# Half-rows of the adaLN weights on another schedule, and the first attention scores ahead of the modulation rows

## Chip, cores and metric

One core of a Trainium2 chip runs the kernel. The metric is the device time of one execution in microseconds (us); lower is better. TensorE does matmuls and transposes, VectorE (DVE), ScalarE (ACT) and GpSimd (POOL) do the elementwise work, and the queue of SyncE (SP) issues nearly all big loads. Every engine works through its own list of instructions in order and waits on semaphores for the others.

## What is computed

One layer of a diffusion backbone, 512 latent tokens and 256 context tokens, width 1024, all float32. Cut to what matters here:

```
sh_a, sc_a, g_a, sh_f, sc_f, g_f = split(silu(c) @ w_ada + b_ada, 6)   # w_ada: 1024 x 6144
hx = rmsnorm(x, g_pre_mix) * (1 + sc_a) + sh_a      # the context likewise, from c_ctx
q, k, v, p = split(hx @ w_in)                       # 4 heads; q1,q2,k1,k2 of 64, v of 128; p: 512 channels
q, k = rope2d(q), rope2d(k)
a  = softmax(q1 k1' / 8) - lam * softmax(q2 k2' / 8)    # 512 queries x 768 keys, per head
y  = concat(rmsnorm(a v) * 0.8, pool_mix(p)) @ w_out
x  = x + g_a * rmsnorm(y, g_post_mix)
h  = rmsnorm(x, g_pre_ffn) * (1 + sc_f) + sh_f
x  = x + g_f * rmsnorm(moe(h), g_post_ffn)          # 64 routed experts, top 8, and one shared
```

`pool_mix` takes four centred means over 2, 4, 8 and 16 tokens, subtracts the channel itself, multiplies each group of 128 channels by a 128x128 matrix (`w_pool`), adds a bias and scales.

## The kernel before

**The modulation vectors.** `w_ada` is used in two parts. Its first 2048 columns (`sh_a`, `sc_a`) are multiplied on TensorE before the input projection, which needs them. The other 4096 columns (`g_a`, `sh_f`, `sc_f`, `g_f`) are needed only after attention, as rows that are the same on all 128 partitions (`arow`, in the tile `rows`). They come in 16 *half-rows*: for each `k` from 0 to 7 a tile `wrow[0]` (columns 2048 to 4095 of `w_ada`) and a tile `wrow[1]` (columns 4096 to 6143), each 128 partitions x 2048, 1 MB. Partition p holds row 8p+k of the matrix. Each half-row is multiplied by silu(c) of its row and added into `part`, 128 x 4096 floats in the tile `ring`:

- `wrow[0]`: one DVE instruction, `add_half_row(k)` (L1238), multiplies and adds; it raises `s_part[0]`.
- `wrow[1]`: ACT multiplies (L618), POOL adds (L504); that raises `s_part[1]`.

There is one buffer for each of the two, so SP (L402) issues `wrow[i]` of k only when `s_part[i]` is at k, in the order i=0, i=1 for each k. After the last, TensorE sums `part` over its partitions: eight matmuls with a matrix of ones, 512 columns each (L904, the *modulation rows*, numbered cc = 0 to 7), and DVE takes each out of PSUM into `rows`, multiplied with a gain row where the reference has one (L1294, L1296, L1298). The three gain rows (`grow`: `g_post_mix`, `g_pre_ffn`, `g_post_ffn`, each broadcast to 128 partitions, 512 KB) are loaded into the space of `wrow[0]` and `wrow[1]`, once both sums are done (L408).

**The input projection** (L888) makes 22 outputs n of 8 accumulating matmuls each, in four PSUM banks in turn: n = 0 to 3 the context's keys, 4 to 7 the queries, 8 to 11 the keys, 12 to 15 the pooling channels, 16 to 21 the values. Output n may start when ACT has emptied the bank of n-4. ACT empties them in order (L605 to L613) and has the multiplies of `wrow[1]` between them, each with a wait for its load. DVE rotates n = 4 to 11 (four instructions, L1246 to L1249; two buffers `raw`, so ACT's copy of n waits for the rotation of n-2) and makes the pooling differences of n = 12 to 15 (L1266 to L1279). `add_half_row` stands between these.

**Behind it on TensorE** come four pooling products (L896), then the modulation rows, then attention: 16 units u (four query tiles x four heads). `scores(u)` (L921) fills three PSUM banks, u even 0 to 2, u odd 3 to 5. For each unit DVE finds the maxima (`score_maxima`, L1357 and L1358), ACT takes exponentials and their sums (L631, two of 128x768, into `e12[u % 3]`), DVE forms the difference of the softmaxes (`difference`, L1364 to L1366), TensorE turns it (L936), ACT copies it (L639) and TensorE multiplies it with the values (`attend`, L943). Banks 6 and 7 (`pp[3]`) hold the turned probabilities and the products. `pp[i]` is the pair of banks 2i and 2i+1. In the list of TensorE `turn_probabilities(k-2)`, `scores(k+1)`, `attend(k-2)` follow each other.

**After attention**: output projection, router, shared expert, then a loop over blocks of 64 token slots, whose expert weights (3 MB each, 64 experts) SP streams into a ring of six buffers. SP issues the shared expert's weights after the last modulation row, and expert 1 to 3 after the last row of `h` is there.

Of the kernel before, what the change touches and what calls it, by code (L numbers as in the profile page):

```python
# [23 lines left out]
P = 128  # L24
D = 1024
# [81 lines left out]
def build(nc, a, hbuf, sums, out):  # L107
    with ExitStack() as ctx:
# [73 lines left out]
        sumB = rows[:, 2064:2064 + TP]  # L182
        wpool = rows[:, 3072:3584].rearrange("p (g e) -> p g e", g=4)

        e12 = [ring[:, c0:c0 + 2 * KEYS].rearrange("p (s n) -> p s n", s=2) for c0 in (6144, 7680, 20480)]
# [93 lines left out]
        s_grow = sem("gain_rows_loaded")  # L279
# [89 lines left out]
        block = ctx.enter_context(nc.Block())  # L369

        NSMALL = 8

        UNITS = NT * HEADS
        OUT_POOL = [(j, n) for j in range(HEADS, KD) for n in range(2)]
# [5 lines left out]
        def _(sp):  # L380
# [9 lines left out]
            sp.wait_ge(s_tp, NC_ + NT)  # L390
            sp.dma_start(wpool, a["w_pool"][0].rearrange("g c e -> c g e")).then_inc(s_wpool, 16)

            sp.wait_ge(s_pz, 1)
            sp.dma_start(part[0:1, :], a["b_ada"][0:1, 2 * D:6 * D]).then_inc(s_brow, 16)

            for k in range(KD):
                for i in range(2):
                    if k == 0:
                        sp.wait_ge(s_ad2, 1)
                    else:  # L400
                        sp.wait_ge(s_part[i], k)
                    sp.dma_start(wrow[i], wada[:, k, 2 * D + 2048 * i:2 * D + 2048 * i + 2048])\  # L402
                      .then_inc(s_wrow[i], 16)

            for i in range(2):
                sp.wait_ge(s_part[i], KD)
            for i, name in enumerate(("g_post_mix", "g_pre_ffn", "g_post_ffn")):
                sp.dma_start(grow[:, i, :], a[name].to_broadcast([P, D])).then_inc(s_grow, 16)  # L408

            sp.wait_ge(s_ip, 22)  # L410
            sp.dma_start(w_out, a["w_out"][0].rearrange("(j p) n -> p j n", p=P)).then_inc(s_wout, 16)
# [155 lines left out]
        def _(act):  # L567
# [33 lines left out]
            for n in range(22):  # L601
                bank = pp[(n % 4) // 2][:, 512 * (n % 2):512 * (n % 2) + 512]
                act.wait_ge(s_ip, n + 1)
                if n < 4:
                    act.copy(kT[:, n, 0:CTX], bank[:, 0:CTX]).then_inc(s_ipe, 1)  # L605
                elif n < 12:
                    if n >= 6:
                        act.wait_ge(s_rope, n - 5)
                    act.copy(raw[:, n % 2, :], bank).then_inc(s_ipe, 1)
                elif n < 16:  # L610
                    act.copy(pT[:, n - 12, :], bank).then_inc(s_ipe, 1)
                else:
                    act.copy(vv[:, n - 16, :], bank).then_inc(s_ipe, 1)  # L613
                if n % 2 == 0 and 4 <= n < 20:

                    k = (n - 4) // 2
                    act.wait_ge(s_wrow[1], 16 * (k + 1))
                    act.activation(wrow[1], wrow[1], ACT.Copy, scale=sc2[:, k, 0:1]).then_inc(s_pmul, 1)  # L618

# [213 lines left out]
        def _(pe):  # L833
# [54 lines left out]
                    last = pe.matmul(o, l, r, start=(k == 0), stop=(k == KD - 1))  # L888
                last.then_inc(s_ip, 1)

            pe.wait_ge(s_wpool, 16)
            pe.wait_ge(s_ipe, 22)
            pe.wait_ge(s_small, 16 * NSMALL)
            for g in range(4):
                pe.wait_ge(s_pd, g + 1)
                pe.matmul(pp[g // 2][:, 512 * (g % 2):512 * (g % 2) + 512], wpool[:, g, :], pT[:, g, :],  # L896
                          start=True, stop=True).then_inc(s_pm, 1)

            for i in range(2):
                pe.wait_ge(s_part[i], KD)  # L900
            for cc in range(8):
                if cc >= 4:
                    pe.wait_ge(s_adre, cc - 3)
                pe.matmul(pp[2 + (cc % 4) // 2][:, 512 * (cc % 2):512 * (cc % 2) + 512], ones,  # L904
                          part[:, 512 * cc:512 * cc + 512], start=True, stop=True).then_inc(s_adr, 1)

            pe.wait_ge(s_rope, 8)
            pe.wait_ge(s_poolout, 4)

            def scores(u):  # L910

                if u == 1:
                    pe.wait_ge(s_adre, 8)
                if u >= 2:
                    pe.wait_ge(s_exp, 2 * (u - 1))
                t, h = divmod(u, HEADS)
                for s, c0, n in ((0, 0, 512), (1, 0, 256), (1, 256, 512), (0, 512, 256)):
                    o0 = 2 * KEYS * (u % 2) + KEYS * s + c0
                    if (s, c0) == (0, 512):
                        pe.wait_ge(s_scs, u + 1)  # L920
                    last = pe.matmul(psum[:, o0:o0 + n], qT[64 * s:64 * s + 64, h, t * P:(t + 1) * P],  # L921
                                     kT[64 * s:64 * s + 64, h, c0:c0 + n], start=True, stop=True)
                    if (s, c0) == (1, 0):
                        last.then_inc(s_scs, 1)
                last.then_inc(s_sc, 1)

            def turn_probabilities(u):

                pe.wait_ge(s_a, u + 1)
                if u:  # L930
                    pe.wait_ge(s_aTe, u)
                for c in (3, 4, 5, 0, 1, 2):
                    if c == 0 and u:
                        pe.wait_ge(s_oe, u)
                    o0 = c // 3 * 512 + c % 3 * P
                    last = pe.transpose(pp[3][:, o0:o0 + P], e12[u % 3][:, 0, c * P:(c + 1) * P], ident)  # L936
                last.then_inc(s_aTp, 1)
# [51 lines left out]
            def logits(t):  # L989
# [5 lines left out]
                    last = pe.matmul(pp[3][:, 0:E], hTt[t][:, k, :], w_r[:, k, :], start=(k == 0), stop=(k == KD - 1))  # L995
                last.then_inc(s_lg, 1)

            scores(0)
            scores(1)
            for k in range(1, UNITS + 2):  # L1000
                if k >= 2:
                    turn_probabilities(k - 2)
# [185 lines left out]
        def _(dve):  # L1188
# [52 lines left out]
            for n in range(4, 12):  # L1241
# [6 lines left out]
                then(dve.tensor_tensor(swp, swp, sin, ALU.mult))  # L1248
                then(dve.tensor_tensor(dst, dst, swp, ALU.add))  # L1249
                dve.sem_inc(s_rope, 1)  # L1250
                if n % 2:
                    add_half_row((n - 5) // 2)

            dve.wait_ge(s_small, 16 * NSMALL)
            for i in range(2):
# [4 lines left out]
            for g, w in enumerate(WINDOWS):  # L1260
# [17 lines left out]
                then(dve.tensor_tensor(cur[:, T - 8:], cur[:, T - 8:], fac[:, 8:16], ALU.mult))  # L1278
                then(dve.scalar_tensor_tensor(p, cur, 1.0 / w, p, ALU.mult, ALU.subtract))  # L1279
                dve.sem_inc(s_pd, 1)  # L1280
                add_half_row(4 + g)
            for g in range(4):
                dve.wait_ge(s_pm, g + 1)
                dve.tensor_scalar(poolT[:, g, :], pp[g // 2][:, 512 * (g % 2):512 * (g % 2) + 512],
                                  bpool[:, g:g + 1], pscale[:, g:g + 1], ALU.add, ALU.mult).then_inc(s_poolout, 1)

            dve.wait_ge(s_grow, 48)
            for cc in range(8):
                dve.wait_ge(s_adr, cc + 1)
                dst = rows[:, 512 * cc:512 * cc + 512]  # L1290
                src = pp[2 + (cc % 4) // 2][:, 512 * (cc % 2):512 * (cc % 2) + 512]
# [295 lines left out]
```

## Time and profile before

| | us |
|---|---|
| time, median of 3 runs | 1070.23 (1065.89 to 1071.05) |
| the profiled execution, its own time | 1070.0 |
| span in its profile, first to last instruction | 1068.2 |
| TensorE busy | 968.1 (91%) |
| DVE busy | 544.5 (51%) |
| ACT busy | 374.0 (35%) |
| POOL busy | 510.8 (48%) |

Times inside the profile count from the start of the span. The stages can be told by line: input projection to about 180 us, attention from 199 to about 280, output projection, router and shared expert to about 405, then the loop over the experts. PEclk is the clock granted to TensorE as a share of full speed (2.4 GHz). "Idle before" says what ended an engine's wait. A matmul of float32 has two records in the profile.

### The profile page before, as it was taken

To read this page: it belongs to the slowest core of one execution; us is meant where nothing else is said; L and a number is where in the kernel's file an instruction comes from. 1 tells how busy PE (TensorE), PEld (TensorE's weight loads), DVE (VectorE), ACT (ScalarE), POOL (GpSimd) and SP (SyncE) were. 2 spreads that over 40 slices of the span, in tenths; PEclk is the share of its full clock that TensorE was granted. 3 is DMA by queue.
4 is the path that set the end of the run, shared out by engine and by line. 5 is a ranking of instruction groups with operands and counts; after the bars stand their busy time and mean duration, and the time that the engine had idled before them with its cause. 6 is when DMAs were issued, how large, how long until landed. Compare 5 with 4: busy or idle time off the path is not lost.

```text
span 1068.2 us, 19583 instructions
## 1 busy us (share of the span) xinstructions
PE 968.1 (91%) x5619; PEld 507.2 (47%) x5620; DVE 544.5 (51%) x835; ACT 374.0 (35%) x821; POOL 510.8 (48%) x349
## 2 busy tenths in 40 slices
PE   4999999799999998979999987999899999999960
PEld 0644444366555564545554543555455545555420
DVE  2345687677157833535454443454445544555335
ACT  4211122277345442323333322333233333333322
POOL 0311334000000015857787765677577777877750
PEclk9999999899999999999999999999899999999985
DMA  9944254900000957999998999999999999999816
GB/s 369 346 162 157 79 196 129 399 15 1 1 39 37 404 221 262 391 398 377 366 364 282 397 397 367 377 363 360 373 364 361 354 366 325 378 379 356 293 11 236
DMA packets 78025, 295.13 MB, mean 276 GB/s; under 512 B 18389, under 2 KB 19105, under 8 KB 58289
## 3 DMA queue, kind: packets, MB, share of 16 engines
q1 hardware_dynamic: 50450, 258.01, 61.6%
q0 software_dynamic: 26128, 34.65, 14.0%
q10 hardware_dynamic: 1424, 2.18, 0.6%
q8 instruction: 11, 0.18, 0.1%
q14 instruction: 12, 0.10, 0.0%
HBM read 280.83 MB, written 36.44 MB: 297 GB/s over the span
## 4 chain that ended last, share of the span: by engine, by line
PE 39%; DMA 37%; DVE 6%; issue 6%; POOL 5%; ACT 3%; SPq 3%; ACTq 1%; POOLq 0%; DVEq 0%
DMA wring<-in_w_e_down 25%; PE psum L1116 13%; DMA ring<-in_w_ada 7%; PE psum L1125 6%; DMA xg<-h_rows,gidx 3%; PE psum L921 3%; PE psum L972 3%; PE psum L1082 3%; PE psum L952 3%; PE psum L943 2%; POOL ring L504 2%; POOL xg L515 2%; DVE heads L1247 1%; SPq L429 1%; PE psum L1059 1%
## 5 line engine op out<-in xcount | busy, mean ns | idle before, releaser
L1116 PE MATMUL psum<-wring,rows 128*64 x1664 | 389.5, 388 | 0.6
L1116 PE MATMUL psum<-cur_g,rows 128*64 128x256 f32 x1664 | 389.7, 388 | 0.0
L515 POOL DMA_INDIRECT xg<-h_rows,gidx x214 | 281.0, 1313 | 168.0 <-issue 102.5
L1116 PEld LDWEIGHTS psum<-wring,rows 128*64 128x64 f32 x1664 | 223.2, 139 | 123.0 <-issue 11.6
L1116 PEld LDWEIGHTS psum<-cur_g,rows 128*64 128x64 f32 x1664 | 223.3, 139 | 0.0
L1521 DVE COPY cur_g<-wring 128x2048 f32 x105 | 130.6, 1244 | 149.0 <-issue 77.3
L1125 PE MATMUL psum<-wring,rows 128*64 x420 | 200.8, 601 | 6.0 <-issue 3.6
L522 POOL DMA_INDIRECT expert_sums<-rows,sidx x107 | 176.8, 1653 | 55.6 <-issue 34.5
L1125 PE MATMUL psum<-cur_d,rows 128*64 128x512 f32 x420 | 200.8, 601 | 0.0
L749 ACT COPY cur_d<-wring 128x1024 f32 x104 | 108.8, 1046 | 170.5 <-PE psum L1125 131.2
L1525 DVE STREAM_TRANSPOSE rows<-xg 128x512 f32<-128x512 f32 x105 | 116.3, 1108 | 62.1 <-DMA xg<-h_rows,gidx 61.6
L888 PE MATMUL psum<-actT,ring 128*128 128x512 f32 (+1 forms) x256 | 96.5, 539 | 1.3 <-DVE actT L1223 1.3
L1125 PEld LDWEIGHTS psum<-wring,rows 128*64 128x64 f32 x420 | 57.7, 138 | 82.9 <-issue 68.5
L531 POOL TENSOR_TENSOR heads<-heads 128x512 f32<-128x512 f32 x4 | 5.1, 1268 | 167.9 <-DVE heads L1347 167.9
L504 POOL TENSOR_TENSOR ring<-ring 128x2048 f32<-128x2048 f32 x8 | 36.8, 4602 | 97.7 <-ACT ring L618 97.7
L1543 DVE COPY rows<-psum 128x128 f32<-128x128 f32 x104 | 30.4, 292 | 98.0 <-PE psum L1132 98.0
L817 ACT ACTIVATE rows<-psum 128x128 f32<-128x128 f32 x104 | 28.8, 277 | 147.0 <-PE psum L1116 147.0
L888 PEld LDWEIGHTS psum<-actT,ring 128*128 128x128 f32 x256 | 48.6, 190 | 48.6 <-issue 46.9
L1132 PEld LDWEIGHTS psum<-cst,rows 128*128 128x128 f32 x105 | 14.7, 140 | 115.8 <-DVE rows L1539 113.5
L812 ACT COPY rows<-psum 128x512 f32<-128x512 f32 x105 | 61.0, 581 | 8.6 <-PE psum L1125 4.7
L1132 PE MATMUL psum<-cst,rows 128*128 128x128 f32 x105 | 35.1, 334 | 28.7 <-DVE rows L1539 28.3
L1125 PEld LDWEIGHTS psum<-cur_d,rows 128*64 128x64 f32 x420 | 57.7, 138 | 0.0
(227 smaller groups left out, 938.7 us busy)
## 6 DMA issues: line engine op xcount, KB each, us to landing
wring<-in_w_e_gate SPq DMA_DIRECT2D x64, 1024.0 KB, 8.5
wring<-in_w_e_up SPq DMA_DIRECT2D x64, 1024.0 KB, 12.0
wring<-in_w_e_down SPq DMA_DIRECT2D x64, 1024.0 KB, 18.7
ring<-in_w_ada SPq DMA_DIRECT2D x20, 1024.0 KB, 5.8
ring<-in_w_in SPq DMA_DIRECT2D x4, 2048.0 KB, 29.2
heads<-in_w_ada SPq DMA_DIRECT2D x4, 1024.0 KB, 23.3
ring<-in_w_out SPq DMA_DIRECT2D x1, 4096.0 KB, 17.3
acc<-expert_sums SPq DMA_DIRECT2D x8, 512.0 KB, 7.4
```

The lines of the kernel that those rows point to most:

```text
L504: pool.tensor_tensor(part[:, 2048:], part[:, 2048:], wrow[1], ALU.add).then_inc(s_part[1], 1)
L515: pool.indirect_dma_start(xg[:, q, 256 * s:256 * s + 256], None, hrows, bass.IndirectOffsetOnAxis(gidx[:, q, s:s + 1].bitcast(U32), 0), bo ...
L522: pool.indirect_dma_start(srows[q], bass.IndirectOffsetOnAxis(sidx[:, q:q + 1].bitcast(U32), 0), ysb[:, q, :], None, bounds_check=2 * T - ...
L749: act.copy(cur_d[:], w[:, :, D // 2:]).then_inc(s_cdn, 1)
L812: act.copy(ysb[:, q, :], pp[0][:, 512 * q:512 * q + 512]).then_inc(s_yev, 1)
L888: last = pe.matmul(o, l, r, start=(k == 0), stop=(k == KD - 1))
L921: last = pe.matmul(psum[:, o0:o0 + n], qT[64 * s:64 * s + 64, h, t * P:(t + 1) * P], kT[64 * s:64 * s + 64, h, c0:c0 + n], start=True, sto ...
L1116: last = pe.matmul(pp[2][SUB * g:SUB * g + SUB, 512 * q:512 * q + 2 * P] .rearrange("p (u f) -> p u f", u=2), xT[:, q, k, :], cur_g[:, q, ...
L1125: last = pe.matmul(pp[0][SUB * g:SUB * g + SUB, 512 * q:512 * q + 512], hTb[:, q, SUB * j:SUB * j + SUB], cur_d[:, j, :] if g else wring[: ...
L1132: pe.transpose(pp[3][:, 512 * q:512 * q + P], hmid, ident).then_inc(s_ht, 1)
L1521: dve.tensor_copy(cur_g[:, q], w[:, :, :, P:]).then_inc(s_cgu, 1)
L1525: dve.transpose(xT[:, q].rearrange("p k (s r) -> p s k r", s=2), xg[:, q, :].rearrange("p (s r k) -> p s k r", s=2, k=KD)).then_inc(s_xte, 1)
```

## The change

- SP issues the first pair of half-rows ahead of the row of `b_ada`; each gain row has its own semaphore and is issued when its own half's sum is done, not both.
- ACT multiplies the half-rows of `wrow[1]` behind the copies of n = 4, 6, 7, 9, 11, 12, 14, 16 (before: 4, 6, 8, ..., 18). DVE adds those of `wrow[0]` after the rotations of n = 5 to 11 and after the first pooling group (before: after n = 5, 7, 9, 11 and after each of the four pooling groups).
- The pooling products go to `pp[2]` and `pp[3]` instead of `pp[0]` and `pp[1]` and no longer wait for the last copy of the projection. `scores(0)` and `scores(1)` follow them, then the modulation rows, which use only `pp[3]`, two banks in turn. Their first four no longer wait for `s_part[1]`.
- The first transpose of probabilities waits for the last modulation row's copy. DVE takes cc = 0 to 3 after the maxima of unit 0, cc = 4 to 7 after the difference of unit 0, then the maxima of unit 1.
- `e12` starts with the buffer that does not overlap `part`.

```diff
-        e12 = [... for c0 in (6144, 7680, 20480)]
+        e12 = [... for c0 in (20480, 6144, 7680)]
...
+        HALF_ROWS = (4, 6, 7, 9, 11, 12, 14, 16)
...
-            sp.wait_ge(s_pz, 1)
-            sp.dma_start(part[0:1, :], a["b_ada"][0:1, 2 * D:6 * D]).then_inc(s_brow, 16)
             for k in range(KD):
                 for i in range(2):
...
+                if k == 0:
+                    sp.wait_ge(s_pz, 1)
+                    sp.dma_start(part[0:1, :], a["b_ada"][0:1, 2 * D:6 * D]).then_inc(s_brow, 16)
-            for i in range(2):
-                sp.wait_ge(s_part[i], KD)
             for i, name in enumerate(("g_post_mix", "g_pre_ffn", "g_post_ffn")):
-                sp.dma_start(grow[:, i, :], a[name].to_broadcast([P, D])).then_inc(s_grow, 16)
+                sp.wait_ge(s_part[i // 2], KD)
+                sp.dma_start(grow[:, i, :], a[name].to_broadcast([P, D])).then_inc(s_grow[i], 16)
...
-                if n % 2 == 0 and 4 <= n < 20:
-                    k = (n - 4) // 2
+                if n in HALF_ROWS:
+                    k = HALF_ROWS.index(n)
                     act.wait_ge(s_wrow[1], 16 * (k + 1))
...
-            pe.wait_ge(s_wpool, 16)
-            pe.wait_ge(s_ipe, 22)
-            pe.wait_ge(s_small, 16 * NSMALL)
-            for g in range(4):
-                pe.wait_ge(s_pd, g + 1)
-                pe.matmul(pp[g // 2]..., wpool[:, g, :], pT[:, g, :], ...).then_inc(s_pm, 1)
-            for i in range(2):
-                pe.wait_ge(s_part[i], KD)
-            for cc in range(8):
-                if cc >= 4:
-                    pe.wait_ge(s_adre, cc - 3)
-                pe.matmul(pp[2 + (cc % 4) // 2]..., ones, part[:, 512 * cc:512 * cc + 512], ...)
-            pe.wait_ge(s_rope, 8)
-            pe.wait_ge(s_poolout, 4)
+            def pool_products():
+                pe.wait_ge(s_wpool, 16)
+                for g in range(4):
+                    pe.wait_ge(s_pd, g + 1)
+                    pe.matmul(pp[2 + g // 2]..., wpool[:, g, :], pT[:, g, :], ...).then_inc(s_pm, 1)
+            def modulation_rows():
+                pe.wait_ge(s_small, 16 * NSMALL)
+                pe.wait_ge(s_poolout, 4)
+                for cc in range(8):
+                    if cc % 4 == 0:
+                        pe.wait_ge(s_part[cc // 4], KD)
+                    if cc >= 2:
+                        pe.wait_ge(s_adre, cc - 1)
+                    pe.matmul(pp[3][:, 512 * (cc % 2):...], ones, part[:, 512 * cc:512 * cc + 512], ...)
             def scores(u):
+                if u == 0:
+                    pe.wait_ge(s_rope, 8)
+                    pe.wait_ge(s_ipe, 22)
                 if u == 1:
-                    pe.wait_ge(s_adre, 8)
+                    pe.wait_ge(s_poolout, 2)
...
             def turn_probabilities(u):
                 if u:
                     pe.wait_ge(s_aTe, u)
+                else:
+                    pe.wait_ge(s_adre, 8)
...
+            pool_products()
             scores(0)
             scores(1)
+            modulation_rows()
...
-                if n % 2:
-                    add_half_row((n - 5) // 2)
+                if n > 4:
+                    add_half_row(n - 5)
...
-                add_half_row(4 + g)
+                if g == 0:
+                    add_half_row(KD - 1)
...
-            dve.wait_ge(s_grow, 48)
-            for cc in range(8):
+            def keep_modulation_row(cc):
...
+                if r != 1 and c0 == 0:
+                    dve.wait_ge(s_grow[max(r - 1, 0)], 16)
...
             score_maxima(0)
-            for k in range(UNITS + 1):
-                if k >= 1:
+            for cc in range(4):
+                keep_modulation_row(cc)
+            difference(0)
+            for cc in range(4, 8):
+                keep_modulation_row(cc)
+            score_maxima(1)
+            for k in range(1, UNITS + 1):
+                if k >= 2:
                     difference(k - 1)
                 if k + 1 < UNITS:
                     score_maxima(k + 1)
```

## Rows read from the trace of the kernel before

**Rows 1.** Page: the span, and the loads with us from issue to landing.
```profile
span 1068.2 us, 19583 instructions
...
ring<-in_w_out SPq DMA_DIRECT2D x1, 4096.0 KB, 17.3
```
**Rows 2.** Windows: busy us of each engine, granted clock, DMA share, GB/s.
```profile
400.00:1068.00 668.00, 601.39 (x4281) 311.91 (x4281) 316.39 (x433) 226.88 (x539) 454.17 (x318) 0.96 0.95 340
```
**Rows 3.** Chain that ended last, in order of time: start, us, what.
```profile
80.87 6.87 DMA ring<-in_w_ada
...
96.59 2.36 DVE ring L1238
...
149.69 4.79 DMA ring<-in_w_ada
154.51 2.01 ACT ring L618
156.59 4.70 POOL ring L504
...
185.40 6.26 DMA ring<-in_g_post_ffn
```
**Rows 4.** Timeline of TensorE: start, us, line, count, wait before and its releaser.
```profile
145.60 34.60 PE L888 MATMUL psum<-ring,actT 128*128 128x512 f32 x80 [1.89 <-ACT heads L611]
181.42 3.67 PE L896 MATMUL psum<-heads,rows 128*128 128x512 f32 x8 [1.22 <-issue]
184.93 3.60 PE L904 MATMUL psum<-ring,cst 128*128 128x512 f32 x8
192.43 6.74 PE L904 MATMUL psum<-ring,cst 128*128 128x512 f32 x8 [3.91 <-DVE rows L1298]
199.10 3.52 PE L921 MATMUL psum<-heads 64*128 64x512 f32 x16
205.02 3.03 PE L921 MATMUL psum<-heads 64*128 64x512 f32 x8 [2.40 <-ACT ring L631]
...
209.16 1.89 PE L921 MATMUL psum<-heads 64*128 64x512 f32 x8
...
244.43 1.89 PE L921 MATMUL psum<-heads 64*128 64x512 f32 x8
```
**Rows 5.** Timeline of SP: start, us in its queue, line, load.
```profile
184.55 0.33 SPq L408 DMA_DIRECT2D ring<-in_g_post_mix  x1
...
345.65 0.43 SPq L429 DMA_DIRECT2D wring<-in_w_e_gate  x1
```
**Rows 6.** Timeline of ACT.
```profile
61.35 0.58 ACT L609 COPY rows<-psum 128x512 f32<-128x512 f32 x1 [6.49 <-PE psum L888]
69.20 2.00 ACT L618 ACTIVATE ring<-ring,vec 128x2048 f32<-128x2048 f32 x1 [7.26 <-DMA ring<-in_w_ada]
...
203.09 0.90 ACT L631 ACTIVATE ring<-psum,actT 128x768 f32<-128x768 f32 x1 [20.26 <-DVE actT L1358]
```
**Rows 7.** Timeline of DVE.
```profile
72.47 3.95 DVE L1247 TENSOR_TENSOR heads<-rows,rope 128x512 f32<-128x512 f32 x1
76.46 0.69 DVE L1248 TENSOR_TENSOR rows<-rows,rope 128x512 f32<-128x512 f32 x1
...
182.56 3.38 DVE L1284 TENSOR_SCALAR actT<-psum,vec 128x512 f32<-128x512 f32 x4 [4.40 <-PE psum L896]
...
201.10 1.76 DVE L1357 TENSOR_REDUCE actT<-psum 128x2 f32<-128x1536 f32 x1 [0.76 <-PE psum L921]
...
205.51 1.02 DVE L1366 SCALAR_TENSOR_TENSOR ring<-ring,actT 128x768 f32<-128x768 f32 x1
```
**Rows 8.** Timeline of POOL.
```profile
71.36 4.52 POOL L504 TENSOR_TENSOR ring<-ring 128x2048 f32<-128x2048 f32 x1 [21.37 <-ACT ring L618]
...
168.11 5.05 POOL L504 TENSOR_TENSOR ring<-ring 128x2048 f32<-128x2048 f32 x1 [6.84 <-ACT ring L618]
```
**Rows 9.** A window of 2 us: columns as in rows 2.
```profile
192.00:194.00 2.00, 1.57 (x2) 0.84 (x3) 2.00 (x4) 0.00 (x0) 0.00 (x0) 0.50 1.02 416
```

More of the change, by code:

```diff
@@ L183, in build @@
         wpool = rows[:, 3072:3584].rearrange("p (g e) -> p g e", g=4)
-        e12 = [ring[:, c0:c0 + 2 * KEYS].rearrange("p (s n) -> p s n", s=2) for c0 in (6144, 7680, 20480)]
+        e12 = [ring[:, c0:c0 + 2 * KEYS].rearrange("p (s n) -> p s n", s=2) for c0 in (20480, 6144, 7680)]
         aT = ring[:, 9216:10752].rearrange("p (b c q) -> p b c q", b=2, c=NKEY)
@@ L278, in build @@
         s_dots = sem("lambda_dots")
-        s_grow = sem("gain_rows_loaded")
+        s_grow = [sem(f"gain_row_loaded{i}") for i in range(3)]
         s_wout = sem("w_out_loaded")
@@ L889, in _ @@
                 last.then_inc(s_ip, 1)
-            pe.wait_ge(s_wpool, 16)
-            pe.wait_ge(s_ipe, 22)
-            pe.wait_ge(s_small, 16 * NSMALL)
-            for g in range(4):
-                pe.wait_ge(s_pd, g + 1)
-                pe.matmul(pp[g // 2][:, 512 * (g % 2):512 * (g % 2) + 512], wpool[:, g, :], pT[:, g, :],
-                          start=True, stop=True).then_inc(s_pm, 1)
-            for i in range(2):
-                pe.wait_ge(s_part[i], KD)
-            for cc in range(8):
-                if cc >= 4:
-                    pe.wait_ge(s_adre, cc - 3)
-                pe.matmul(pp[2 + (cc % 4) // 2][:, 512 * (cc % 2):512 * (cc % 2) + 512], ones,
-                          part[:, 512 * cc:512 * cc + 512], start=True, stop=True).then_inc(s_adr, 1)
-            pe.wait_ge(s_rope, 8)
-            pe.wait_ge(s_poolout, 4)
+            def pool_products():
+                pe.wait_ge(s_wpool, 16)
+                for g in range(4):
+                    pe.wait_ge(s_pd, g + 1)
+                    pe.matmul(pp[2 + g // 2][:, 512 * (g % 2):512 * (g % 2) + 512], wpool[:, g, :], pT[:, g, :],
+                              start=True, stop=True).then_inc(s_pm, 1)
+            def modulation_rows():
[6 more added lines that the diff above has]
+                        pe.wait_ge(s_adre, cc - 1)
+                    pe.matmul(pp[3][:, 512 * (cc % 2):512 * (cc % 2) + 512], ones, part[:, 512 * cc:512 * cc + 512],
+                              start=True, stop=True).then_inc(s_adr, 1)
             def scores(u):
+                if u == 0:
+                    pe.wait_ge(s_rope, 8)
+                    pe.wait_ge(s_ipe, 22)
                 if u == 1:
-                    pe.wait_ge(s_adre, 8)
+                    pe.wait_ge(s_poolout, 2)
                 if u >= 2:
@@ L1280, in _ @@
                 dve.sem_inc(s_pd, 1)
-                add_half_row(4 + g)
+                if g == 0:
+                    add_half_row(KD - 1)
             for g in range(4):
                 dve.wait_ge(s_pm, g + 1)
-                dve.tensor_scalar(poolT[:, g, :], pp[g // 2][:, 512 * (g % 2):512 * (g % 2) + 512],
+                dve.tensor_scalar(poolT[:, g, :], pp[2 + g // 2][:, 512 * (g % 2):512 * (g % 2) + 512],
                                   bpool[:, g:g + 1], pscale[:, g:g + 1], ALU.add, ALU.mult).then_inc(s_poolout, 1)
-            dve.wait_ge(s_grow, 48)
-            for cc in range(8):
+            def keep_modulation_row(cc):
                 dve.wait_ge(s_adr, cc + 1)
                 dst = rows[:, 512 * cc:512 * cc + 512]
-                src = pp[2 + (cc % 4) // 2][:, 512 * (cc % 2):512 * (cc % 2) + 512]
+                src = pp[3][:, 512 * (cc % 2):512 * (cc % 2) + 512]
                 r, c0 = cc // 2, 512 * (cc % 2)
+                if r != 1 and c0 == 0:
+                    dve.wait_ge(s_grow[max(r - 1, 0)], 16)
                 if r == 1:
```

## The prediction

> **What bounds the kernel now.** The page comes first: the span is 1068.2 us [rows 1], the profiled execution took 1070.0, so 1.8 lie around the span. The median is 1070.23; the sum below is made against 1070.0 and carries over as it stands. In the windows the loop over the experts takes 668 of these microseconds at a DMA share of 0.95 [rows 2]; the change touches nothing in it. Its stream starts with a load issued at 345.65 [rows 5], after the last row of `h`, and from attention to that row TensorE works almost without a pause. So the question is when attention starts, and the chain and the timelines are read between 60 and 210 us.
>
> Three things are to be seen there. First, the input projection: output 4 is done when ACT starts its copy at 61.35 [rows 6], output 21 at 145.60 + 34.60 = 180.2 [rows 4]. Less the one stall of 1.89, 17 outputs took 117.0 us, 6.88 each. Second, the half-rows. In the late part of the chain a `wrow[1]` is loaded in 4.79, multiplied in 2.01 and added in 4.70 [rows 3]: 11.5, with SP's 0.1 about 11.6. In the early part two loads stand 99.34 - 80.87 = 18.5 us apart [rows 3]. There SP waits for DVE's half, which is added only after every second rotation, and that rotation waits for ACT, which is itself held on a load. The last add ends at 184.5, when SP issues the first gain row [rows 5]. Third, the hole before attention: pooling products at 181.42, four modulation rows at 184.93, then 3.91 us of nothing until the last gain row has landed (185.40 + 6.26), four more rows in 6.74 us, and `scores(0)` only at 199.10 [rows 3, 4]. ACT is idle 20.26 us before the first exponentials at 203.09 [rows 6].
>
> **The projection in the new order.** TensorE needs the copy of n-4 before output n. Up to k = 1 nothing changes: the multiply of k = 0 starts at 69.20 [rows 6], and the k = 1 load lands at 80.87 + 6.87 = 87.7 [rows 3]. The new order of `b_ada` moves a row of 16 KB behind the first pair, whose adds have slack. From k = 1 on DVE adds after each rotation, n = 5+k, and ACT has always copied that output before it waits for the half-row of k. The circle that gave 18.5 is gone, and the pace is that of the `wrow[1]` chain, 11.6. ACT's places are early enough (k = 7 stands behind output 16, done at 61.35 + 12 x 6.88 = 143.9), so the load sets the time. The k = 7 load lands at 87.7 + 6 x 11.6 = 157.3, multiply and add end at 164, where the trace of before has 184.5. The gain rows follow and land before the projection ends.
>
> Does ACT's waiting stop TensorE? The copy of 17 stands behind the multiply of k = 7 and ends at 157.3 + 2.0 + 0.6 = 159.9. Output 21 needs it at 61.35 + 16 x 6.88 = 171.4: 11.5 us to spare over 6 rounds. The copy of 13, behind k = 5, ends at 136.7 and is needed at 143.9: 7.2 over 4 rounds, so nearly the same pace would use up both. The same sum for the copies of 8, 10, 12 and 15 leaves 7.6, 9.8, 11.9 and 9.4. So the stall of 1.89 goes, and the projection ends at 178.3.
>
> **From there to the steady part of attention**, at full clock. A modulation row takes 3.60 / 4 = 0.90, `scores` 3.52 / 2 = 1.8 [rows 4], maxima 1.76 and their scaling 0.2, a copy of four pooling products 3.38 / 4 = 0.85 [rows 7]; a copy of a modulation row 0.7 (as the 512-element operation of 0.69 [rows 7], a stand-in), the two exponentials with their sums 1.9 (between 203.09 and the scores(2) that wait for them, 205.02 [rows 4, 6]), `difference` 1.5 (0.5 before its 1.02 [rows 7]).
>
> - Pooling products 178.4 to 182.0: the wait of 1.22 in front of them is gone [rows 4]. DVE's copies end at 183.0 and stand on nobody's path.
> - `scores(0)` 182.0 to 183.8, `scores(1)` to 185.6. Maxima of unit 0: 184.0 to 185.9; its exponentials to 187.8.
> - Modulation rows 0 to 3 on TensorE 185.6 to 189.2; DVE follows, 186.6 to 190.1; `difference(0)` to 191.6.
> - TensorE has cc 4 and 5 ready meanwhile. DVE takes them to 193.0, cc 6 and 7 to 195.1, each pair through the two banks.
> - Maxima of unit 1 to 197.1, its exponentials to 199.0. Hidden in this: `scores(2)` (194.3 to 196.1) and the first transpose (196.1 to 197.3).
> - `scores(3)` at 199.1. Before it began at 209.16 [rows 4].
>
> From `scores(3)` on both orders are one: units follow at (244.43 - 209.16) / 8 = 4.41 us [rows 4]. `w_out`, issued at the end of the projection in both, lands in 17.3 us at worst [rows 1], and its first reader comes over 50 us behind `scores(3)` (13 units). So everything behind moves by 209.2 - 199.1 = 10.1 us. In parts: 1.9 of stall, 1.2 of wait, 14.0 between pooling products and `scores(0)` (185.1 to 199.1), together 17.1, of which 7 come back as modulation rows that DVE takes between the maxima of units 0 and 1.
>
> **The clock.** After the 3.91 us of idle the granted clock reads 0.50 [rows 9], which is 1.2 GHz of the two levels 1.2 and 2.4, and four modulation rows take 6.74 instead of 3.60 [rows 4]. After 2.40 us idle, `scores(2)` takes 3.03 instead of 1.8. In the new order TensorE works until 191.1, then has pauses of 1.3 and 1.8. Bounds: nothing, or cc 6 and 7 at 1.69 (1.6 more) and a slow `scores` and `attend` behind them (1.4 more), 3.0. The nearest rows, the 2.40 pause, cost 1.2; these pauses are shorter with work between. I take 0.4: 10.1 - 0.4 = 9.7, and 1070.0 - 9.7 = 1060.3. The Trainium skill (TensorE: Matmul & The Clock Gate, Part 1) says that the slow state is the default and that activity releases it; a stage that DVE paces, as this one is, would then stay slow. By that rule the dearer bound holds, 1070.0 - 7.1 = 1062.9. The trace agrees that idle time brings the slow level, and does not show how pauses this short count.
>
> **Rivals.**
>
> *TensorE slow through the start of attention* (the dearer bound): 1063. For it, the 3.03 row; against, the shorter pauses.
>
> *DVE holds POOL up.* A rotation's multiply took 3.95 against 0.69, and ended just after POOL's add (71.36 + 4.52) [rows 7, 8]; one POOL add took 5.05 against 4.5 [rows 8]. So one waits for the other. DVE now has one add of 2.36 [rows 3] for each pair. If it came first each time, the pace would be 11.6 + 2.4 = 14.0; the copy of 17 stands at 87.7 + 84.0 + 2.6 = 174.3, 2.9 too late, and the time is 1070.0 - 9.7 + 2.9 = 1063.2. The Trainium skill (SBUF — State Buffer, Who interferes with whom) has it as an exclusive lock between a DVE instruction with two SBUF inputs and a GpSimd one that reads SBUF, held by whichever starts first; by it this worst order is possible. Against it: POOL starts 2.0 us after the load that DVE waits for beside it, and 5.05 is the longest of the eight.
>
> *ACT's waits stop the projection* (the other side). TensorE stalls from a pace of (171.4 - 2.6 - 87.7) / 6 = 13.5 (13.4 by the copy of 13); each us more costs 6; the gain of 9.7 is gone at 15.1. At the old early pace of 18.5 the price is 6 x 5.0 = 30, the time 1070.0 - 9.7 + 30 = 1090. For it, 18.5 was the pace while ACT and DVE were coupled; against, the coupling is taken out in the code, and the old late part shows 11.6.
>
> *The gain is lost behind.* If the expert stream were set by something else than its start, the time would stay at 1070. For it, DMA share 0.95 [rows 2]; against, its first load waits for the rows of `h`, which the shifted chain makes.
>
> **How the numbers follow.** The forecast 0.76, TensorE slow 0.06, POOL held up 0.05, lost behind 0.09, projection stopped 0.04. Half a per cent, 5.3 us, is about what a measurement of this kernel can tell. The first three are faster, 0.87; the fourth the same, 0.09; the last slower, 0.04. The three runs lie from 4.3 below to 0.8 above their median. The forecast's own range is 1056 (less those 4.3) to 1063; the one given, 1055.5 to 1066, takes in both 1063 cases and a part of the gain lost, and leaves out the last two.
>
> **What the profile would show.** No stall of L888; its end at 178.3; POOL's last add ended near 164 and adds 11.6 apart from k = 1; `scores(0)` at 182; ACT's first exponentials at 186; `scores(3)` at 199; units 4.41 apart; the first routed expert's load at 335.5. The prediction is wrong if a copy of ACT comes late for TensorE, if the granted clock stays at 0.50 beyond 200, or if the loop takes longer for starting earlier.

## The result and the profile after

The changed kernel takes 1057.3 us (four runs, 1054.87 to 1058.55) beside 1070.64 for the kernel before (four runs): ratio 0.988, 95% interval 0.9844 to 0.9916. Forecast were 1060.3 and a range of 1055.5 to 1066. In two later sets of runs, told below, the same kernel took 1060.72 and 1059.79 us, ratios 0.9918 (0.9899 to 0.9938) and 0.9934 (0.9907 to 0.996).

The page of the changed kernel, its span:
```profile
span 1053.1 us, 19585 instructions
```
TensorE's timeline of the changed kernel answers to [rows 4]:
```profile
136.55 41.36 PE L888 MATMUL psum<-ring,actT 128*128 128x512 f32 x96
177.75 3.60 PE L896 MATMUL psum<-heads,rows 128*128 128x512 f32 x8
181.28 3.52 PE L925 MATMUL psum<-heads 64*128 64x512 f32 x16
184.73 5.87 PE L908 MATMUL psum<-ring,cst 128*128 128x512 f32 x12
191.44 1.98 PE L908 MATMUL psum<-ring,cst 128*128 128x512 f32 x4 [0.85 <-DVE rows L1307]
193.36 1.89 PE L925 MATMUL psum<-heads 64*128 64x512 f32 x8
...
197.98 1.89 PE L925 MATMUL psum<-heads 64*128 64x512 f32 x8 [1.93 <-ACT ring L631]
```
The projection (L888) has no stall left and ends at 177.9. The pooling products follow at once, then `scores(0)` and `scores(1)` (the sixteen records of L925), then the modulation rows (L908), of which two wait 0.85 for DVE. `scores(3)` starts at 197.98; before it was 209.16 [rows 4].

POOL's timeline, second to fourth and last add:
```profile
89.53 4.51 POOL L504 TENSOR_TENSOR ring<-ring 128x2048 f32<-128x2048 f32 x1 [14.04 <-ACT ring L618]
100.96 4.52 POOL L504 TENSOR_TENSOR ring<-ring 128x2048 f32<-128x2048 f32 x1 [6.92 <-ACT ring L618]
112.35 4.90 POOL L504 TENSOR_TENSOR ring<-ring 128x2048 f32<-128x2048 f32 x1 [6.87 <-ACT ring L618]
...
158.37 4.53 POOL L504 TENSOR_TENSOR ring<-ring 128x2048 f32<-128x2048 f32 x1 [6.88 <-ACT ring L618]
```
From k = 1 on the adds are (158.37 - 89.53) / 6 = 11.5 us apart, and the last ends at 162.9, 15 us before the projection. Before, an early round took 18.5 [rows 3]. Three pieces of the chain inside that round, from the half-row that landed at 87.7 to the next load:
```profile
89.67 0.57 ACT rows L609
...
91.05 3.87 DVE heads L1247
...
99.34 6.80 DMA ring<-in_w_ada
```
ACT multiplies its half-row first (2.0) and copies the output after it; DVE rotates that output, and only then adds its own half-row (96.59) and frees the buffer. The second operation of the rotation takes 3.87 and not 0.69, since POOL's add of 89.84 to 94.35 is running: 3.2 of the 18.5 are that. The same operation takes 3.9 in four early rounds. In SP's queue the first routed expert's load answers to [rows 5]:
```profile
334.48 0.43 SPq L429 DMA_DIRECT2D wring<-in_w_e_gate  x1
```
345.65 - 334.48 = 11.2 us earlier, the same 11.2 as at `scores(3)`. The span shrank by 15.1. The other 3.9 us lie behind that load: 722.6 us from it to the end before, 718.6 after (experiment 6).

### The profile page after: what moved, and what is told of

It reads as the page before. It is cut to its first block, busy times and chain, and to the rows that moved or that the text cites. A ratio compares the mean times of both kernels' runs of the same rounds, so it can differ in the third digit from the quotient of the medians.

```text
span 1053.1 us, 19585 instructions
## 1 busy us (share of the span) xinstructions
PE 963.8 (92%) x5619; PEld 506.1 (48%) x5620; DVE 547.2 (52%) x835; ACT 374.0 (36%) x821; POOL 506.1 (48%) x349
## 4 chain that ended last, share of the span: by engine, by line
PE 53%; DMA 34%; issue 4%; DVE 3%; ACT 2%; SPq 2%; POOL 1%; ACTq 1%; DVEq 0%; POOLq 0%
DMA wring<-in_w_e_down 26%; PE psum L1124 13%; PE psum L888 13%; PE psum L1133 6%; DMA xg<-h_rows,gidx 4%; PE psum L978 3%; PE psum L1090 3%; PE psum L958 3%; PE psum L925 3%; PE psum L949 2%; DMA ring<-in_w_ada 2%; SPq L429 1%; PE psum L1067 1%; PE psum L1112 1%; PE psum L1140 1%
## 5 line engine op out<-in xcount | busy, mean ns | idle before, releaser
L515 POOL DMA_INDIRECT xg<-h_rows,gidx x214 | 274.8, 1284 | 164.7 <-issue 102.0
L888 PE MATMUL psum<-actT,ring 128*128 128x512 f32 (+1 forms) x256 | 96.5, 539 | 1.3 <-DVE actT L1231 1.3
L888 PEld LDWEIGHTS psum<-actT,ring 128*128 128x128 f32 x256 | 48.5, 190 | 48.7 <-issue 46.9
L812 ACT COPY rows<-psum 128x512 f32<-128x512 f32 x105 | 60.9, 580 | 11.5 <-DMA expert_sums<-rows,sidx 6.8
```

The source lines that it names most:

```text
L515: pool.indirect_dma_start(xg[:, q, 256 * s:256 * s + 256], None, hrows, bass.IndirectOffsetOnAxis(gidx[:, q, s:s + 1].bitcast(U32), 0), bo ...
L812: act.copy(ysb[:, q, :], pp[0][:, 512 * q:512 * q + 512]).then_inc(s_yev, 1)
```

## The experiments

All fourteen profiled executions stand in one table. The columns are times in the profile: start of POOL's last add, start of `scores(0)` and of `scores(3)`, the first routed load, and the us from that load to the end of the span.

| kernel | last add | scores(0) | scores(3) | routed load | from there | ratio (95%) |
|---|---|---|---|---|---|---|
| before | 179.96 | 199.10 | 209.16 | 345.65 | 722.6 | |
| before, again | 177.40 | 197.22 | 207.91 | 345.30 | 723.3 | one execution, 1070.43 us |
| changed | 158.37 | 181.28 | 197.98 | 334.48 | 718.6 | 0.988 (0.9844 to 0.9916) |
| changed, again | 155.75 | 181.04 | 197.75 | 335.67 | 723.2 | 0.9918 (0.9899 to 0.9938) |
| changed, third | 158.69 | 181.44 | 198.15 | 336.13 | 723.5 | 0.9934 (0.9907 to 0.996) |
| schedule alone | 155.72 | 188.94 | 197.49 | 333.98 | 719.2 | 0.9904 (0.9878 to 0.993) |
| schedule alone, again | 158.80 | 189.35 | 198.73 | 335.98 | 720.1 | 0.9906 (0.9881 to 0.9932) |
| order alone | 176.48 | 182.81 | 199.51 | 337.36 | 722.0 | 0.9944 (0.9922 to 0.9966) |
| old places of ACT | 160.12 | 181.48 | 198.19 | 336.17 | 723.1 | one execution, 1061.16 us |
| old places of DVE | 200.47 | 213.79 | 230.49 | 366.98 | 720.5 | one execution, 1089.26 us |
| pace raised | 189.06 | 195.80 | 212.50 | 350.54 | 723.5 | 1.0026 (0.9998 to 1.0053) |
| maxima first | 158.95 | 181.37 | 199.43 | 335.91 | 718.6 | one execution, 1056.34 us |
| DVE's edit alone | 160.06 | 189.25 | 198.74 | 335.86 | 718.6 | 0.9924 (0.99 to 0.9948) |
| rows in the projection | 158.46 | 184.76 | 195.78 | 332.25 | 720.3 | 0.9895 (0.9866 to 0.9924) |

A row without a ratio is one profiled execution; what is said of it rests on its profile. Ratios are against the kernel before in the same set of runs.

**1. The new schedule without the new order.** The kernel before with SP's, ACT's and DVE's edits for the half-rows and gain rows; TensorE's list and DVE's list behind the projection stay old.

> The kernel before with only the new schedule of the half-rows and gain rows; TensorE's and DVE's order behind the projection stays old. If the hole before attention came only from late half-rows, this alone closes most of it: projection ends at 178.3, last POOL add at 163 as in the changed kernel, pooling products 179.6 to 183.2, eight modulation rows to 190.4 at full clock, scores(0) at 190.5 (before 199.1), scores(3) 8.9 later at 199.3 (before 209.2, changed kernel 198.0). Gain about 9.9 us, time near 1060.5. Rival: the order of attention ahead of the modulation rows is what pays; then this run gains only the stall of 1.9 and scores(3) stays near 207.

TensorE's timeline of this run:
```profile
178.47 3.67 PE L896 MATMUL psum<-heads,rows 128*128 128x512 f32 x8 [0.72 <-issue]
181.98 7.03 PE L904 MATMUL psum<-ring,cst 128*128 128x512 f32 x16
188.94 3.52 PE L921 MATMUL psum<-heads 64*128 64x512 f32 x16
194.86 1.89 PE L921 MATMUL psum<-heads 64*128 64x512 f32 x8 [2.40 <-ACT ring L631]
```
The hole [rows 4] is gone: all eight modulation rows run in one piece, 7.03 us, and the clock does not fall there. `scores(3)` stands at 197.49, 1.8 earlier than expected: the projection ended 0.5 earlier, the wait behind it was 0.5 shorter, the rows and the stretch from `scores(0)` on a few tenths each. That is 11.7 us before the old place, and the routed load (333.98) is 11.7 earlier too: the whole gain.

**2. The new order without the new schedule.** The changed kernel with the old half-row places, the row of `b_ada` issued first again, and one wait for both sums ahead of the gain rows. The half-row places:
```diff
-        HALF_ROWS = (4, 6, 7, 9, 11, 12, 14, 16)
+        HALF_ROWS = (4, 6, 8, 10, 12, 14, 16, 18)
...
-                if n > 4:
-                    add_half_row(n - 5)
+                if n % 2:
+                    add_half_row((n - 5) // 2)
...
-                if g == 0:
-                    add_half_row(KD - 1)
+                add_half_row(4 + g)
```


> The changed kernel with the old schedule of half-rows and gain rows, so only the order behind the projection is new. Last POOL add at 184.5, projection end 180.2 as before. scores(0), scores(1) at 183.8 to 187.5 hide the end of the half-rows; the third gain row lands near 191.7, which cc 6 and 7 need only at 194. scores(3) near 200.5, gain about 8.5 us, time near 1062. If both parts fill the same hole, the two gains (9.9 and 8.5) sum to far more than the whole (11.2). Rival: the parts are independent; then e1 and e2 gain what adds up to 11.2, one of them under 5.

The load came 8.3 us earlier, the ratio is 0.9944. Alone the two parts gain 11.7 and 8.3 us at that load, together 11.2 in the first profile, not 20.0: they fill the same hole. One takes away what the modulation rows waited for, the other puts attention into the wait.

**3. Does the order add anything to the schedule?** Schedule alone and the whole change in one set of runs:

> The new schedule without the new order, as in the first such run (first routed load at 333.98, projection to scores(3) at full clock). Theory: the order of attention ahead of the modulation rows adds nothing on top, because with half-rows done by 163 the eight rows run on TensorE without a pause (7.03 us for eight); time equal to the whole change within 0.2%, first routed load within 1.5 of 334.5. Rival: the order has a value of its own; then this run is slower than the whole change by over 0.3% (3 us).

> The whole change, beside the run without its order. First routed load 334.3 where the clock stays at 1.00 behind the pause of 1.93, 335.7 where it reads 0.50 for some 3 us, as it did in two of three looks at this order. Ratio to the kernel before 0.990, from the shift of 10 to 11 us.

1056.89 us (1054.12 to 1058.33) for the schedule alone, 1059.79 (1056.56 to 1062.9) for the whole change; the routed loads at 335.98 and 336.13. At the routed load the order adds nothing that can be measured. Whether it costs something stays open. The times were expected to agree within 0.2%, the ratio of the whole change to be 0.990; the medians differ by 2.9 us (0.27%) with overlapping runs, and the ratio is 0.9934. In the set before, the schedule alone had 1057.26 and the whole change 1060.72, 3.5 us the same way; only the very first set has the whole change at 1057.3. Nothing in front of the routed load shows such a difference, and no run here tells a cost of the order from scatter behind that load. Why the order adds nothing is seen in the changed kernel's DVE timeline:
```profile
183.28 1.76 DVE L1368 TENSOR_REDUCE actT<-psum 128x2 f32<-128x1536 f32 x1 [0.64 <-PE psum L925]
...
190.70 1.28 DVE L1307 SCALAR_TENSOR_TENSOR rows<-psum,ring 128x512 f32<-128x512 f32 x2
192.60 0.69 DVE L1309 TENSOR_TENSOR rows<-psum,ring 128x512 f32<-128x512 f32 x1 [0.62 <-PE psum L908]
193.46 0.69 DVE L1309 TENSOR_TENSOR rows<-psum,ring 128x512 f32<-128x512 f32 x1 [0.17 <-PE psum L908]
194.07 1.75 DVE L1368 TENSOR_REDUCE actT<-psum 128x2 f32<-128x1536 f32 x1
```
The maxima of unit 1 start at 194.07 though `scores(1)` has been ready since 184.8; eight copies and a difference stand before them. With the schedule alone TensorE needs 8.6 us from `scores(0)` to `scores(3)`, with the 7.0 of the rows in front; with the new order it starts `scores(0)` 7.7 us sooner and needs 16.7.

**4. Which edit of the schedule?** The changed kernel with ACT's multiplies back behind 4, 6, ..., 18:

> The changed kernel with ACT's multiplies back at outputs 4, 6, 8, ..., 18. Theory: the old early pace of 18.5 us came from DVE adding only after every second rotation; ACT's places do not matter. Then POOL's adds stay 11.5 apart from k = 1 on, the last ends by 165, the projection ends at 177.8, scores(3) at 198.0, and the first routed load stays at 334.5. Rival: ACT's places set the pace; then the adds are 13.8 or more apart (two outputs of 6.88) and the last ends after 178.

and with DVE's adds back at their old places, ACT's new ones kept (the last two hunks of experiment 2):

> The changed kernel with DVE's adds back after the rotations 5, 7, 9, 11 and the four pooling groups; ACT's new places stay. Theory (DVE's places set the pace): adds of POOL 18.5 apart for k = 1 to 4. ACT now waits for k = 2 after output 7, ahead of outputs 8 and 9, and DVE's add of k = 2 stands after the rotation of 9, so the circle of waits is closed as before or tighter; last add after 185, TensorE stalls in the projection because ACT's copies come late, end of the projection later than 180.2. Rival (ACT's places set it): adds 11.5 apart, last at 163.

POOL's adds with DVE's new places and ACT's old ones:
```profile
89.89 4.52 POOL L504 TENSOR_TENSOR ring<-ring 128x2048 f32<-128x2048 f32 x1 [14.01 <-ACT ring L618]
101.59 5.02 POOL L504 TENSOR_TENSOR ring<-ring 128x2048 f32<-128x2048 f32 x1 [7.18 <-ACT ring L618]
...
147.57 4.51 POOL L504 TENSOR_TENSOR ring<-ring 128x2048 f32<-128x2048 f32 x1 [6.80 <-ACT ring L618]
```
(147.57 - 89.89) / 5 = 11.5. Only the last add comes 12.6 behind the one before (160.12), because its multiply stands behind the copy of output 18; it still ends 13 us ahead of the projection's end. Beyond that ACT's places do not matter. (`scores(3)` is at 198.19 as expected; the load, expected at 334.5, is at 336.17, since the clock fell behind `scores(3)`, of which more below.) With ACT's new places and DVE's old ones, POOL and TensorE:
```profile
108.19 4.51 POOL L504 TENSOR_TENSOR ring<-ring 128x2048 f32<-128x2048 f32 x1 [13.83 <-ACT ring L618]
129.69 4.51 POOL L504 TENSOR_TENSOR ring<-ring 128x2048 f32<-128x2048 f32 x1 [16.98 <-ACT ring L618]
151.24 4.50 POOL L504 TENSOR_TENSOR ring<-ring 128x2048 f32<-128x2048 f32 x1 [17.04 <-ACT ring L618]
```
```profile
130.14 15.81 PE L888 MATMUL psum<-actT,ring 128*128 128x512 f32 x32 [6.81 <-ACT rows L609]
151.77 10.05 PE L888 MATMUL psum<-ring,actT 128*128 128x512 f32 x16 [5.83 <-ACT heads L611]
170.27 16.22 PE L888 MATMUL psum<-ring,actT 128*128 128x512 f32 x32 [8.44 <-ACT heads L611]
189.56 20.87 PE L888 MATMUL psum<-ring,actT 128*128 128x512 f32 x48 [3.07 <-ACT heads L611]
```
Two of the gaps are 21.5, worse than the old 18.5. ACT waits for a half-row ahead of copies that DVE's rotations need before they reach the add which would free the buffer. TensorE stalls 24 us in four places and runs some outputs behind them at the slow clock (10.05 for sixteen records, 7.03 at full clock); the pooling products start 32.5 us later than in the changed kernel, so the slow clock costs some 8 us more. The time is 1089.26, where the kernel before has a median of 1069.58 in the same set. The change without its DVE places makes the kernel slower by some 20 us.

The DVE edit by itself, on the kernel before, all else old (the gain rows have three semaphores here too, but the old waits):

> The kernel before with one edit only: DVE adds a half-row after every rotation from output 5 on and the last after the first pooling group. ACT's places, the order of b_ada, the gain rows (all three when both sums are done) and TensorE's order stay old. Theory: this alone breaks the circle of waits; POOL's adds 11.5 apart, the last ends by 165, scores(0) near 189.5, first routed load near 334.5, gain 10 to 11 us, ratio 0.990. Rival: the other parts of the schedule carry some of the gain; then the load is later than 336.5.

0.9924, load at 335.86, 9.8 us earlier, where 334.5 and 0.990 were expected; the last add and `scores(0)` are where they were expected, and the load is later by no more than the clock's price behind `scores(2)`, 1.6 us. This edit of four lines carries the gain; the order of `b_ada`, the gain rows one by one and ACT's places carry nothing that shows.

**5. Where would it turn?** The changed kernel with POOL slowed, by clears that nothing uses:
```diff
+                for i in range(4):
+                    pool.memset(xg[:], 0.0).then_inc(s_px, 1)
+                    pool.wait_ge(s_px, 4 * k + i + 1)
                 pool.tensor_tensor(part[:, 2048:], part[:, 2048:], wrow[1], ALU.add)...
```


> The changed kernel with four extra clears of an unused tile (128 x 1024, 0.95 us each, one behind the other) ahead of each of POOL's eight adds; they compute nothing that is used. It raises the pace of the half-rows from 11.4 to about 15.3. Theory, with the working of the prediction: TensorE stalls in the projection once the pace is over 13.5, and each us more costs 6: the copy of output 17 ends at 87.4 + 6 x 15.3 + 2.6 = 181.8 where 171.2 is due, 10.6 late; projection ends near 188.5, time 10.6 above the changed kernel, level with the kernel before. Rival: the copies have slack in some other way (TensorE's four banks), stall under 2 us.

TensorE and ACT of this run:
```profile
138.60 7.10 PE L892 MATMUL psum<-ring,actT 128*128 128x512 f32 x16 [1.51 <-ACT heads L615]
153.92 30.25 PE L892 MATMUL psum<-ring,actT 128*128 128x512 f32 x64 [8.22 <-ACT heads L615]
185.31 7.13 PE L892 MATMUL psum<-ring,actT 128*128 128x512 f32 x16 [1.14 <-ACT heads L617]
192.28 3.60 PE L900 MATMUL psum<-heads,rows 128*128 128x512 f32 x8
```
```profile
182.78 2.00 ACT L622 ACTIVATE ring<-ring,vec 128x2048 f32<-128x2048 f32 x1 [12.92 <-DMA ring<-in_w_ada]
184.69 2.03 ACT L617 COPY heads<-psum 128x512 f32<-128x512 f32 x4
```
The stalls come where the rule puts them, and the pooling products start at 192.28 instead of 177.75, 14.5 later; expected were 10.6. The rule held and the pace was mis-sized: the adds stand (189.06 - 93.70) / 6 = 15.9 apart, not 15.3. Put in, it gives 87.4 + 6 x 15.9 + 2.6 - 171.2 = 14.2. Four of the six gaps are 15.4 to 15.6. The widest, 17.4, follows an add that starts at 109.33 and takes 6.26, not 4.5: DVE's half-row add had started at 108.87. So POOL was held up by DVE here, once inside these gaps. The routed load comes 4.9 us behind the kernel before (350.54 against 345.65), where the prediction's 6 us for each us of pace above 15.1 give 4.8; the ratio is 1.0026.

**6. The loop behind.** The changed kernel again, and the kernel before again:

> The changed kernel once more. The span fell by 15.1 us between the two profiles while the first routed expert's load came only 11.2 us earlier (345.65 to 334.48); from that load to the end it took 722.6 before and 718.6 after. Theory: the 4 us more are the scatter of single executions; then the distance from that load to the end is again between 717 and 724 with no bond to the kernel, and the ratio over more rounds settles near (1070.4 - 11.2) / 1070.4 = 0.9895. Rival: the expert loop itself became shorter; then this profile shows near 718.6 again and the kernel before near 722.6, and the ratio stays at 0.986.

> The kernel before once more, for its profile alone. Theory (scatter): first routed load at 345.6 again within 0.5, and from there to the end anything between 717 and 724. Rival (the loop is shorter in the changed kernel): near 722.6 again.

From the routed load to the end the changed kernel took 718.6, 723.2 and 723.5 us in three profiles, the kernel before 722.6 and 723.3. The loop did not become shorter with the change; the 3.9 us of the first comparison are scatter of single executions. All fourteen profiles lie between 718.6 and 723.5; what sets the place of one in this band stays open. The ratio came to 0.9918, not to the 0.9895 expected: the load stood 1.2 us later than in the first profile, and the rest of that miss is not explained.

**7. Can `scores(3)` come sooner?** First the maxima of unit 1 ahead of rows 4 to 7 (the buffers moved for it are left out here):
```diff
...
             difference(0)
+            score_maxima(1)
             for cc in range(4, 8):
                 keep_modulation_row(cc)
-            score_maxima(1)
```


> The changed kernel with DVE taking the maxima of unit 1 before modulation rows 4 to 7 and not after (the second buffer of exponentials and the turned probabilities are moved in memory so that this is free of races). Theory: in the changed kernel scores(3) waits 1.93 us for the exponentials of unit 1, which wait for the maxima behind eight copies on DVE. Moved ahead, the exponentials of unit 1 end by 194.7, the last copy comes at 195.9, the first transpose is then what scores(3) waits for: scores(3) near 197.0, 1.0 earlier than 198.0. Rival: the stage is set by TensorE and DVE together, and scores(3) moves by under 0.3.

This theory fell: `scores(3)` came 1.5 later. TensorE's timeline:
```profile
193.40 3.46 PE L908 MATMUL psum<-ring,cst 128*128 128x512 f32 x4 [2.71 <-DVE rows L1307]
196.80 1.89 PE L925 MATMUL psum<-heads 64*128 64x512 f32 x8
```
The wait moved: DVE now takes the maxima while TensorE needs a free bank, for 2.71 us, and the two rows behind that run at the slow clock, 3.46 instead of 1.98. Then work was moved instead of a wait, four modulation rows into the projection, where DVE is idle (the main lines):
```diff
             for n in range(22):
+                if n == 21:
+                    pe.wait_ge(s_small, 16 * NSMALL)
+                    for cc in range(4):
+                        modulation_row(cc)
...
+            for cc in range(4):
+                keep_modulation_row(cc)
...
             score_maxima(0)
-            for cc in range(4):
+            score_maxima(1)
+            for cc in range(4, 6):
                 keep_modulation_row(cc)
             difference(0)
-            for cc in range(4, 8):
+            for cc in range(6, 8):
                 keep_modulation_row(cc)
-            score_maxima(1)
```


> The whole change, and besides: modulation rows 0 to 3 stand on TensorE between outputs 20 and 21 of the projection, DVE copies them while TensorE works on output 21, and DVE takes the maxima of unit 1 before rows 4 to 7. (Buffers of exponentials and of turned probabilities are moved in memory.) Theory: TensorE has the same work in this stage, but no pause over 1.2 us. Projection with four rows ends at 181.3, pooling products 185.0, scores(0) and (1) 188.5, rows 4 to 7 by 193.3, scores(2) 195.1, scores(3) at 196.2, against 198.0; the clock stays at 1.00. Gain 1.8 us over the whole change at full clock, first routed load at 332.5. Rival: as with the maxima moved ahead, another pause takes the place, and the load comes at 334 or later.

Its TensorE timeline:
```profile
170.93 3.60 PE L873 MATMUL psum<-ring,cst 128*128 128x512 f32 x8
174.37 7.03 PE L901 MATMUL psum<-ring,actT 128*128 128x512 f32 x16
181.23 3.60 PE L910 MATMUL psum<-heads,rows 128*128 128x512 f32 x8
...
191.24 1.98 PE L873 MATMUL psum<-ring,cst 128*128 128x512 f32 x4 [1.05 <-DVE rows L1310]
...
195.78 1.89 PE L933 MATMUL psum<-heads 64*128 64x512 f32 x8
```
One pause of 1.05 is left, `scores(3)` starts at 195.78 (expected 196.2) and the load at 332.25 (expected 332.5). At 1054.94 us, 0.9895, it has the lowest median of its set, beside 1056.89 and 1059.79; against the schedule alone the difference of 2.0 us is inside the scatter.

## Why the prediction was right

**The sum.** Forecast 9.7 us, measured 13.3, 8.2 and 7.2 in three sets (the medians' differences), the middle one 8.2; at the routed load 10.8, 9.6 and 9.2 against the kernel before at 345.3. The forecast lies inside. What the profiled pair of the first set has beyond its 11.2 at the load lies in the loop. That the sum comes so near the later profiles is in part luck: the chain to `scores(3)` came out 1.1 us better than forecast, the clock about 1 us dearer, and the two cancel.

**The half-rows.** Pace 11.6 forecast, 11.5 measured; last add ended 164, measured 162.9. The circle with DVE's adds was the cause: taking it out alone gives the gain; putting it back alone puts the routed load 366.98 - 334.48 = 32.5 us behind the changed kernel's.

**The projection.** No stall, end at 178.3 forecast, 177.9 measured.

**From there on.** `scores(0)` at 182, measured 181.3; `scores(3)` at 199.1, measured 198.0. The last copy of a modulation row was expected to end at 195.1 and ended at 194.15, because the pooling products began 0.7 sooner and the handovers between TensorE and DVE were a little shorter.

**The clock.** This term was mis-sized: 0.4 taken, between bounds of nothing and 3.0. The pauses were 0.85 and 1.93. In the first profile the clock read 1.00 throughout. In the third, this window of 2 us, its granted clock in the third column from the end:
```profile
200.00:202.00 2.00, 2.00 (x8) 1.35 (x8) 0.97 (x1) 0.56 (x2) 0.00 (x0) 0.50 0.96 399
```
`scores(4)` then follows `scores(3)` by 5.87 us instead of 4.37: 1.5 us. The same (1.4 to 1.6) in the second profile and with the order alone, the old places of ACT and the raised pace, but not with the old places of DVE: five of seven profiles with this pause. Of the two parts of the dearer bound, the slow rows 6 and 7 (1.6) did not come, the slow stage behind `scores(3)` (1.4) did, mostly. Nearer would have been 1.2 to 1.5, and the forecast about 1061.3. The nearest rows themselves were priced too low: behind the pause of 2.40 the kernel before needs 8.51 from `scores(2)` to `scores(4)`, the schedule alone, at full clock, 6.99. That is 1.5, not the 1.2 of `scores(2)` by itself. The Trainium skill (TensorE: Matmul & The Clock Gate, Part 1) says that activity releases the slow state; the slow stretches here ended with TensorE busy at unit after unit, as that says. That a stage paced by DVE would stay slow was the prediction's own step from it, and it did not come: from 185 to 197 the clock read 1.00 in all three profiles of the changed kernel, and the dearer bound, 3.0, was twice what came.

**The rivals.** DVE hardly held POOL up: its adds took 4.5, one 4.90; in experiment 5, where POOL starts later, two took 6.21 and 6.26. In the changed kernel it went the other way, since POOL's add starts first. DVE's timeline:
```profile
107.71 2.35 DVE L1246 SCALAR_TENSOR_TENSOR ring<-ring,vec 128x2048 f32<-128x2048 f32 x1 [0.23 <-DVE heads L1257]
...
124.80 5.93 DVE L1246 SCALAR_TENSOR_TENSOR ring<-ring,vec 128x2048 f32<-128x2048 f32 x1 [2.57 <-DMA ring<-in_w_ada]
```
The add that starts at 124.80 meets POOL's of 124.08 to 128.58 and takes 5.93 instead of 2.35; three others take 4.44 to 5.70. The Trainium skill (SBUF — State Buffer, Who interferes with whom) says that issue order decides who blocks; the trace agrees. DVE's own row had slack for it, so it cost nothing here; before, the same hold stood in the circle of 18.5. ACT's waits did not stop the projection, and experiment 5 shows from which pace they would. With DVE's old places they did: 1089.26, where this rival was priced 1090. That these agree so well is luck, since the gaps there were not 18.5 throughout and 8 us of it are the slow clock. The gain was not lost behind: the loop took the same time from an earlier start.

**What the prediction did not see.** It priced both parts of the change as one sum of 10.1. Each alone gives most of it, and the order adds nothing once the half-rows are early. The 14.0 us between pooling products and `scores(0)` were booked as taken by the order; without it they shrink to the 7.0 of the rows themselves, which is what the order pays back later.

## What to carry to other kernels

When a prefetch through one buffer runs slower than load, use and release take, find the engine list in which the release stands behind something that itself waits for the load; here one edit at that place gave all the gain that shows at the routed load, and the change without it cost some 20 us. Price the parts of a change alone as well as together: two that fill the same hole do not add. When the work of a stage is paced by two engines in turn, moving a wait can only move the pause, as it did here; moving work to where the second engine was idle shortened the stage by 2.2 us (`scores(3)` at 195.78 against 197.98, one profile).

## What the runs showed of the hardware

A pause of 1.93 us of TensorE was followed by a granted clock of 0.50 in five profiles of seven, and a pause of 2.40 in two of three with the schedule alone or DVE's edit alone (and in both of the kernel before). So the same instruction times can come with or without a price of some 1.5 us. The start of POOL's first add scatters: 67.96, 70.29, 71.36 and 71.80 us in the four profiles that have the old order of `b_ada`. A stall of the projection goes with it: the kernel before showed 1.89 us of stall with 71.36 and 0.39 with 70.29. A half-row add of DVE took up to 6.68 us and not 2.35 when it met an add of POOL, and an add of POOL 6.26 and not 4.5 when DVE's had started 0.5 us before.
